# Gated stage of a decoder trunk: three gate chunks ahead of the values, the samples' values in plain numbers, layer norm's factor and bias behind the mixing

## The edit

- PE: the first three gate chunks come ahead of the values, side by side: for each of the eight contraction chunks, all three sums. The fourth gate chunk comes behind the samples' values, the other four stay behind the values of the prompt. The weight tile of chunks 0 to 3 and its quarters move ahead of those of the values (`GU0` is now before `GV0`, and `GU4` holds the last four).
- Samples' values: no longer the third row block of the split product. ACT makes `hs` (eight small copies with a factor), PE makes eight plain products per half into four groups of rows (`gvs`), ACT copies the sum out, a product with `sum4` adds the groups.
- Layer norm: `row_norm` only subtracts and multiplies. The factor `lng` is transposed to a column (`lnT`) and applied when the mixed sums are taken from PSUM (a three-operand instruction in place of the addition). The bias goes through the mixing matrices by eight products more (`shift`), which DVE adds to `b_s`. For the samples' output GpSimd applies factor and bias (`gvo`).
- DVE builds the samples' mixing matrices `wsS` with one instruction in place of eight.

```diff
+    for c in range(3):
+        A.add(("gu", c), "dve")
+    for half in range(2):
+        A.add(("gvs", half), "act")
+    A.add(("gu", 3), "dve")
...
# GpSimd
+        pool.wait_ge(mix_ok, KD)
+        pool.wait_ge(gm_in, 48)
+        link(nc.gpsimd.tensor_tensor(gvo[:], gv[0:NS, 2, :], lng[:], ALU.mult))
+        nc.gpsimd.tensor_tensor(gvo[:], gvo[:], lnb[0:NS, :], ALU.add).then_inc(gvo_ok, 1)
...
# ScalarE
-        heads_before(GV0 + WD - 1)
+        heads_before(GU0 + WD - 1)
         raw_heads(2, "fd", range(4, KD), hT_r)
-        heads_before(GV0 + WD)
+        heads_before(GU0 + WD)
+        for c in range(KD):
+            last = nc.scalar.activation(hs[:, c, :], xT[:, c, NP:T], ACT.Copy, scale=gT[:, 16 + c:17 + c])
+        last.then_inc(hs_ok, 1)
...
-        heads_before(GV0 + QU + WD - 1)
+        heads_before(GU0 + 4)
         act.wait_ge(*B.full(("ssq", 2)))
...
+        heads_before(GV0 + 2)
+        for half in range(2):
+            act.wait_ge(*A.full(("gvs", half)))
+            copy(gv[:, 2, CH * half:CH * half + CH], A.ap(("gvs", half))[:]).then_inc(a_act, 1)
+        for c in range(4):
+            if c == 3:
+                heads_before(GV0 + WD)
+            gelu_of(c)
...
# VectorE, row_norm
-            dve.wait_ge(gm_in, 48)
             for m in range(3):
                 r = ROWS[m]
-                link(v.tensor_scalar(gv[0:r, m, :], gv[0:r, m, :], mv[0:r, m, 0:1], mv[0:r, m, 3:4],
-                                     ALU.subtract, ALU.mult))
+                v.tensor_scalar(gv[0:r, m, :], gv[0:r, m, :], mv[0:r, m, 0:1], mv[0:r, m, 3:4],
+                                ALU.subtract, ALU.mult).then_inc(ln_ok, 1)
                 yield
-                link(v.tensor_tensor(gv[0:r, m, :], gv[0:r, m, :], lng[0:r, :], ALU.mult))
-                yield
-                v.tensor_tensor(gv[0:r, m, :], gv[0:r, m, :], lnb[0:r, :], ALU.add).then_inc(ln_ok, 1)
-                yield
...
+        dve.wait_ge(gm_in, 48)
+        for q in range(2):
+            dve.wait_ge(*A.full(("shift", q)))
+            v.tensor_tensor(bsb[:, 4 * q:4 * q + 4, :], bsb[:, 4 * q:4 * q + 4, :],
+                            A.ap(("shift", q))[:].rearrange("p (g i) -> p g i", g=4), ALU.add).then_inc(a_dve, 1)
+        dve.wait_ge(*A.freed(("shift", 1)))
         for g in range(8):
...
-            v.tensor_tensor(hL[:, g, 0:NP].rearrange("p (c i) -> p c i", c=2),
-                            bank[:, 0:NP].rearrange("p (c i) -> p c i", c=2),
-                            bsb[:, g, :].unsqueeze(1).broadcast_to([P, 2, P]), ALU.add)
+            v.scalar_tensor_tensor(out=hL[:, g, 0:NP].rearrange("p (c i) -> p c i", c=2),
+                                   in0=bank[:, 0:NP].rearrange("p (c i) -> p c i", c=2), scalar=lnT[:, g:g + 1],
+                                   in1=bsb[:, g, :].unsqueeze(1).broadcast_to([P, 2, P]), op0=ALU.mult, op1=ALU.add)
...
# TensorE
-                for m in range(2 if name == "v" else 3):
+                for m in range(2):
...
+        for m in range(3):
+            A.room(pe, ("gu", m))
+            pe.wait_ge(*its_tails_ready(GU0 + m))
+        for c in range(KD):
+            pe.wait_ge(h_tail, 2 * KD + 1 + c)
+            for m in range(3):
+                w_h, w_l = its_heads(GU0 + m), in_tile(GU0 + m, ring_r)
+                read, last = three(A.ap(("gu", m))[:, 0:T], w_h[:, c, :], w_l[:, c, :], hT_r[:, c, :],
+                                   hL_r[:, c, :], c == 0, c == KD - 1)
...
+        sum_of_squares(2)
+        pe.wait_ge(hs_ok, 2)
         for half in range(2):
-            project_tokens_split("gv", half, GV0 + QU * half, hL_r, 2 * KD if half == 0 else None)
-            if half == 0:
-                sum_of_squares(2)
-        pe.wait_ge(ws_in, 16)
+            A.room(pe, ("gvs", half))
+            weights(("gv", half))
+            for c in range(KD):
+                rows = slice(NS * (c % 4), NS * (c % 4) + NS)
+                last = mm(A.ap(("gvs", half))[rows, :], hs[:, c, :], w3(("gv", half))[:, c, :],
+                          start=(c < 4), stop=(c >= 4), skip_group_check=True)
+            last.then_inc(a_full, 1)
+        project_split(("gu", 3), GU0 + 3, hL_r)
+        for half in range(2):
+            project_tokens_split("gv", half, GV0 + QU * half, hL_r)
...
+        for q in range(2):
+            A.room(pe, ("shift", q))
+            for j in range(4):
+                g = 4 * q + j
+                last = mm(A.ap(("shift", q))[:, P * j:P * j + P], lnb[:, P * g:P * g + P], wsT[:, g, :], start=True, stop=True)
+            last.then_inc(a_full, 1)
         pe.wait_ge(ln_ok, 4)
```

More of the change, by code:

```diff
@@ L239, in build @@
     gu = sb("gu", [P, KD, T], stack=gm)
-    lng = sb("lng", [P, D], stack=gm)
+    lng = sb("lng", [NS, D], stack=gm)
+    gvo = sb("gvo", [NS, D], stack=gm)
+    lnrow = sb("lnrow", [8, P], stack=gm)
+    lnT = sb("lnT", [P, 8], stack=gm)
     lnb = sb("lnb", [P, D], stack=gm)
@@ L343, in build @@
     y_half = sem("y_half")
-    hs_ok = sem("hs_ok")
+    hs_ok, gvo_ok, bs_ok = sem("hs_ok"), sem("gvo_ok"), sem("bs_ok")
     ss_zero, ss_ok, ssum_ok, rroot, uT_ok, wrg_ok = (sem(n) for n in
@@ L439, in build @@
         A.add(("wst", q), "act")
-    for c in range(KD):
+    for c in range(4, KD):
         A.add(("gu", c), "dve")
-        if c == 1:
+        if c == 5:
             A.add("wsr", "dve")
+    for q in range(2):
+        A.add(("shift", q), "dve")
     for g in range(8):
@@ L489, in build @@
             stream += [(("fd", half, part), over)]
+    stream += [(("gu", 0), A.full(("gu", 3)))]
     stream += [(("gv", i), A.full(("gv", 2, i))) for i in range(2)]
-    stream += [(("gu", i), A.full(("gu", 4 * i + 3))) for i in range(2)]
+    stream += [(("gu", 1), A.full(("gu", 7)))]
     stream += [(("go", i), A.full(("go", 4 * i + 3))) for i in range(2)]
@@ L514, in build @@
             quarters += [(("fd", half, part), "rows", q) for q in range(min(8, NFB - 8 * part) // 2)]
+    quarters += [(("gu", 0), "cols", c) for c in range(4)]
     for half in range(2):
         quarters += [(("gv", half), "rows", q) for q in range(QU)]
-    quarters += [(("gu", c // 4), "cols", c % 4) for c in range(KD)]
+    quarters += [(("gu", 1), "cols", c) for c in range(4)]
     quarters += [(("go", c // 4), "cols", c % 4) for c in range(KD)]
@@ L522, in build @@
     VQ0 = first_of["v", 0]
-    FD0, GV0, GU0, GO0 = (first_of[t] for t in (("fd", 0, 0), ("gv", 0), ("gu", 0), ("go", 0)))
+    FD0, GU0, GV0, GU4, GO0 = (first_of[t] for t in (("fd", 0, 0), ("gu", 0), ("gv", 0), ("gu", 1), ("go", 0)))
     def in_tile(n, ring=ring):
@@ L1110, in _ @@
                 act.wait_ge(*A.full(("o", u)))
-                hs, i = unit_heads[u], unit_tile[u]
-                nh = len(hs)
-                copy(hT[:, hs[0]:hs[0] + nh, P * i:P * i + P],
+                mine, i = unit_heads[u], unit_tile[u]
+                nh = len(mine)
+                copy(hT[:, mine[0]:mine[0] + nh, P * i:P * i + P],
                      A.ap(("o", u))[:, 0:nh * P].rearrange("p (h t) -> p h t", h=nh)).then_inc(a_act, 1)
@@ L1172, in _ @@
         act.dma_start(wsr[:], a["gm_w_s"][0].rearrange("g i j -> i g j")).then_inc(ws_in, 16)
-        act.dma_start(lng[:], a["gm_ln_g"][0:1, :].broadcast_to([P, D])).then_inc(gm_in, 16)
+        act.dma_start(lnrow[:], a["gm_ln_g"][0].rearrange("(c p) -> c p", p=P)).then_inc(ws_in, 16)
+        act.dma_start(lng[:], a["gm_ln_g"][0:1, :].broadcast_to([NS, D])).then_inc(gm_in, 16)
         act.dma_start(lnb[:], a["gm_ln_b"][0:1, :].broadcast_to([P, D])).then_inc(gm_in, 16)
@@ L1183, in _, with gelu_of @@
         nc.scalar.activation(rt[:], sums[:, 0:T], ACT.Sqrt, bias=epst[:, 0:1], scale=1.0 / D).then_inc(b_act, 1)
+        heads_before(GV0 + 2)
+        for half in range(2):
+            act.wait_ge(*A.full(("gvs", half)))
+            copy(gv[:, 2, CH * half:CH * half + CH], A.ap(("gvs", half))[:]).then_inc(a_act, 1)
+        def gelu_of(c):
+            act.wait_ge(*A.freed(("gu", c)))
+            nc.scalar.activation(gu[:, c, :], gu[:, c, :], ACT.Gelu).then_inc(gelu_ok, 1)
+        for c in range(4):
+            if c == 3:
+                heads_before(GV0 + WD)
+            gelu_of(c)
         for half in range(2):
@@ L1197, in _ @@
         nc.scalar.activation(mv[0:NS, 2, 2:3], mv[0:NS, 2, 1:2], ACT.Sqrt, bias=epst[0:NS, 0:1]).then_inc(lnroot, 1)
[L1198 to L1203, removed]
+        for c in range(4, KD):
+            heads_before(GU4 + c - 3 + WD)
+            gelu_of(c)
         h_heads(mix_ok, 0)
@@ L1220, in _ @@
             heads_before(min(GO0 + m + 1 + WD, GO0 + KD))
+            if m == 4:
+                act.wait_ge(gvo_ok, 1)
+                store(o_gv, gvo[:])
             act.wait_ge(*A.freed(("go", m)))
@@ L1646, in _ @@
             if half == 0:
-                tails_before(GV0 + WD - 1)
-        tails_before(GV0 + QU + WD - 1)
+                tails_before(GU0 + WD - 1)
+        tails_before(GU0 + 4)
```

(71 more changed lines are left out.)

8 lines of the change are left out of this document (5 added, 3 removed).

## The program it belongs to

```python
h = rms_norm(x, g)
u, v = split(gelu(h @ w_in), 2)          # w_in 1024 x 2048: gate u, values v
v = layer_norm(v, ln_g, ln_b)            # over the 1024 columns; v of the samples is an output
ws = w_s * tril(ones)                    # 8 groups, 128 x 128
mixed = einsum('gij,bcjgd->bcigd', ws, vg) + b_s
x = x + (u * mixed) @ w_out
```

## Where the time went without the edit

| | |
|---|---|
| median of 3 runs | 1536.62 us (1536.53 to 1540.98) |
| profiled execution, time | 1536.29 us |
| its span, first to last instruction | 1534.6 us |
| PE busy | 1510.0 us (98%) |
| DVE / ACT / POOL busy | 1209.5 / 979.7 / 166.9 us |

### One profiled run, no edit

The page is one execution under the profiler, slowest core; times in us unless marked ns, Lnnn a source line. Parts: engine busy times, 40 slices in busy tenths (PEclk is TensorE's granted clock), DMA queues, the critical chain, the costliest instruction groups (busy, mean ns, idle before and its releaser), DMA issues.

```text
span 1534.6 us, 21708 instructions
## 1 busy us (share of the span) xinstructions
PE 1510.0 (98%) x8246; PEld 1283.7 (84%) x8246; DVE 1209.5 (79%) x1127; ACT 979.7 (64%) x929; POOL 166.9 (11%) x161
## 2 busy tenths in 40 slices
PE   7999999999999999999999999999999999999998
PEld 5887768999997987888888888888888888888887
DVE  5479665666454958889889888889888888888987
ACT  3344553444345467777777777778777777777775
POOL 2454000000000014801001000000000000100100
PEclk9999999999999999999999999999999999999999
DMA  7366673524655438999999999999999999999990
GB/s 215 120 249 243 241 265 110 178 97 169 230 179 185 150 111 292 375 394 383 395 394 382 395 394 382 395 394 390 386 395 380 377 396 371 379 395 365 371 368 31
DMA packets 199030, 457.30 MB, mean 298 GB/s; under 512 B 12120, under 2 KB 15226, under 8 KB 198970
## 3 DMA queue, kind: packets, MB, share of 16 engines
q1 hardware_dynamic: 190802, 439.34, 77.3%
q0 software_dynamic: 4432, 13.15, 3.1%
q10 hardware_dynamic: 3736, 3.99, 0.8%
HBM read 444.43 MB, written 12.03 MB: 297 GB/s over the span
## 4 chain that ended last, share of the span: by engine, by line
PE 85%; DVE 2%; ACT 0%; issue 0%; DVEq 0%; ACTq 0%
PE bank L1937 18%; PE bank L2401 13%; PE bank L2403 13%; PE bank L2402 13%; PE bank L2415 7%; PE bank L2417 7%; PE bank L2416 7%; PE bank L1924 2%; PE bank L2425 2%; PE bank L2208 1%; PE bank L1932 1%; PE bank L2302 0%; PE bank L2212 0%; DVE ring_r L1360 0%; PE bank L2376 0%
## 5 line engine op out<-in xcount | busy, mean ns | idle before, releaser
L1754 DVE TENSOR_TENSOR wql<-ring,wqh 128x2048 fp32r<-128x2048 f32 x336 | 769.0, 2291 | 108.4 <-ACT wqh L941 108.0
L941 ACT ACTIVATE wqh<-ring 128x2048 fp32r<-128x2048 f32 x336 | 645.0, 1921 | 230.2 <-PE bank L2403 147.9
L2401 PE MATMUL bank<-wqh,xgh 128*128 128x512 f32 x896 | 355.8, 397 | 0.4 <-issue 0.4
L2403 PE MATMUL bank<-wqh,xgl 128*128 128x512 f32 x896 | 350.1, 391 | 0.0
L2402 PE MATMUL bank<-wql,xgh 128*128 128x512 f32 x896 | 349.6, 390 | 0.0
L2403 PEld LDWEIGHTS bank<-wqh,xgl 128*128 128x128 f32 x896 | 168.3, 188 | 35.9
L2401 PEld LDWEIGHTS bank<-wqh,xgh 128*128 128x128 f32 x896 | 168.5, 188 | 34.7 <-issue 0.8
L2402 PEld LDWEIGHTS bank<-wql,xgh 128*128 128x128 f32 x896 | 168.7, 188 | 32.6
L941 ACT ACTIVATE wd<-ring 128x1024 fp32r<-128x1024 f32 x90 | 94.8, 1058 | 129.9 <-PE bank L1937 129.8
L2415 PE MATMUL bank<-wqh,heTh 128*128 128x512 f32 x440 | 171.6, 390 | 0.0
L2417 PE MATMUL bank<-wqh,heTl 128*128 128x512 f32 x440 | 171.5, 390 | 0.0
(11 more groups left out here) (422 smaller groups left out, 2008.6 us busy)
## 6 DMA issues: line engine op xcount, KB each, us to landing
ring<-in_moe_w_gate SPq DMA_DIRECT2D x56, 2048.0 KB, 14.6
ring<-in_moe_w_up SPq DMA_DIRECT2D x56, 2048.0 KB, 14.9
ring<-in_moe_w_down SPq DMA_DIRECT2D x56, 2048.0 KB, 14.6
ring<-in_attn_w_in SPq DMA_DIRECT2D x7, 2048.0 KB, 10.4
ring<-in_ffn_w_gate SPq DMA_DIRECT2D x5, 2048.0 KB, 8.8
ring<-in_ffn_w_up SPq DMA_DIRECT2D x5, 2048.0 KB, 8.0
ring<-in_cache_k SPq DMA_DIRECT2D x16, 512.0 KB, 13.0
ring<-in_cache_v SPq DMA_DIRECT2D x16, 512.0 KB, 5.5
```

The source lines that it names most:

```text
L941: return nc.scalar.activation(dst, src, ACT.Copy)
L1754: return v.tensor_tensor(dst, src, head.bitcast(F32), ALU.subtract)
L2401: mm(bank, xgh[:, k, :], w_h[:, part], start=(k == 0), stop=False)
L2403: last = mm(bank, xgl[:, k, :], w_h[:, part], start=False, stop=(k == KD - 1))
```

## On the chip

About level: a run takes 0.35% more time than it did.

The changed kernel takes 1542.46 us in the median (22 runs), the kernel before 1536.57 us beside it (22 runs). The ratio is 1.0035, with a 95% interval of [1.0027, 1.0043]: 5.4 us slower, between 4.1 and 6.6 (the two medians by themselves are 5.9 apart; the ratio is used throughout). The profiled execution has a span of 1540.9 us, 6.3 more than in the earlier trace rows; the `fd` stage already ended 0.55 us later in it, a difference that no edit explains, so 5.75 us remain for what follows.

What follows compares the result with a forecast made beforehand. PE's list of matmuls and its few gaps bound the kernel (busy 1510.0 of 1534.6 us). List and gaps -4.2, new wait +5.9, clock +1.7 gave +3.4 us: 1539.8 us, range 1535.2 to 1543.0.

Steps and rivals of the forecast that it cites:

- The new wait (g): Before the first three gate chunks, PE waits for the third quarter's tail, 460.49 to 466.4: +5.9 us, bounds 0 and 5.9.
- The clock behind it (h): At PE's restart at 466.4 the clock is at 1.2 GHz: +1.7 us lost, bounds 0 and 3.4.
- rival 3: Clock stays low as long as at 37 to 43 us, or 1.2 GHz comes twice: +5.1 us, chance 0.16.
- The list (a, c, d): PE's matmuls: samples' row block leaves, -11.2 us; samples' products come, +3.7; products with `sum4` come, +2.1.
- `shift` (e): Eight plain products of 128 columns more on PE: 2.6 to 3.8 us, taken as +2.6.
- Gaps before the mixing (b): PE's two gaps before 515.68 and 520.40, ended by DVE's tails, go: -1.47 us.
- The covers: Checks that other work along the stage stays hidden behind PE's list, times without the clock's loss.
- First value quarter: DVE's tail is there at 483.9 and PE wants it at 484.3: a cover of 0.4 us.
- fourth gate quarter: Its head waits for the three chunks' end, about 476.3; head and tail need 2.5 us, covered by squares' sum and samples' products.
- The end of the mixing: DVE's three-operand instructions cost at most 1.6 us more; PE's wait for the last tail is hidden, or 0.2 us.
- GpSimd's two operations: Wanted only at ACT's fifth copy in `go`, with four output chunks of 3.2 us as room: nothing taken.
- 1.2 GHz comes twice: Part of rival 3: the low clock occurs twice, loss 3.4 us or more, total +5.1 us, chance 0.16.

Runs made afterwards that it cites:

- two-chunks order: Changed kernel with two gate chunks side by side and the third behind them: 0.9984 of the kernel before, 7.8 us less than the changed kernel.
- filled gap: Changed kernel with 24 idle 512-column matmuls in PE's gap ahead of the three gate chunks: 1.0020 of the kernel before, 2.3 us less than changed.
- Layer norm's part alone: Kernel before with factor and bias behind the mixing, `shift`, `lnT`, and samples' output on VectorE; values and order as before: 1.0002, no change.
- values' part alone: Changed kernel with two gate chunks first, factor and bias on VectorE ahead of the mixing, no `shift`: 1.0062, 9.5 us slower than the kernel before.

## Afterwards

### Why the prediction was right, and where it missed

The measured time is in the range and on the side that was forecast; the forecast of +3.4 was 2.0 us short of +5.4. The +5.4 is more than the 4.6 us which the prediction took as the least that can be told from no change, a case to which it gave 0.20, though the interval reaches down to 4.1. Step by step:

- **The new wait (g).** Right in place, cause and size. In the changed profile it is 467.05 - 461.04 = 6.0 us (from the start of the last product of `fd` plus one step of 0.13), where 5.9 was forecast, ended by the tail named. The two-chunks order removes it, and with it what hangs on it: 7.8 us against 7.3.
- **The clock behind it (h).** Right, 1.3 us in the profile against 1.7. The filled gap gives 2.3 us, 0.5 to 4.1 if the two intervals are taken as independent, and may hold more than this one stretch; so the runs bear out that there is a cost but not its tenths. The restart after the gap is at 1.2 GHz, as the window of 467.00 to 470.00 shows; with the rule of the Trainium skill, "TensorE: Matmul & The Clock Gate", section "Part 1: The HAM clock gate", that half rate is the idle state, the trace agrees. One reading behind rival 3 was wrong: the products that ran at the low clock from 38.95 us on, twelve of them in 5.43 us, have 288 columns and are not small.
- **The list (a, c, d).** The samples' products take 482.59 - 478.99 = 3.6 us against 3.7, the two products with `sum4` 2.1 as forecast.
- **`shift` (e).** Mis-sized: 526.41 - 524.62 = 1.8 us against 2.6, outside the bounds of 2.6 to 3.8. I split a mixing group by thirds. Two plain products do take 0.64 us from start to start where a small one follows (525.40 - 524.76 above), but eight alike in a row take only 0.22 each. The bound from below was no bound.
- **Gaps before the mixing (b).** Gone, as forecast. Layer norm's part alone shows that this half of the change pays for itself and no more, and the values' part alone shows that the other half needs it: without it PE waits 7.65 us.
- **The covers.** First value quarter, fourth gate quarter, ACT's DMAs and layer norm held. The end of the mixing showed 0.27 us where "hidden, or 0.2" stood.
- **GpSimd's two operations.** This is the step that failed: "I take nothing", with room of four output chunks. I asked who waits for GpSimd, and nobody does early. I did not ask what GpSimd holds while it works. It starts when DVE has written the last product of mixed sum and gate (`hL`), which is the moment at which DVE makes the last two tails, and PE waits for the last of them. That is 1.5 us of gap at 541.92 and 1.5 us at a low clock behind it.

With the measured sizes the sum is -11.2 - 1.5 + 3.6 + 2.1 + 1.8 + 0.15 + 6.0 + 1.3 + 0.27 + 1.47 + 1.5 = +5.5; the profile has 5.75 and the runs +5.4, between 4.1 and 6.6. That the sum and the runs agree to a tenth is luck, since single profiles differ by over 1 us in the clock alone. The rival "1.2 GHz comes twice" came true in its words and nearly in its time (+5.1), but that is luck too: it counted 3.4 us of lost clock, where the profile has 2.8, and its second stretch comes from a gap that I had not named. What stays open is the size of the clock's loss in an execution without a profile.

The order is tied to the samples' products, which is why the values cannot simply come first again: they read the value tiles before DVE overwrites them with their tails, and `hs` needs the last residual. By this argument, which no run tests, some gate work must stand ahead. Two chunks are enough, with no gap; three asked at the start for a quarter that is ready 6 us later. Whether one chunk would do, or three with the third head ahead of the heads and squares in ACT's list, was not tried.

### What to carry to other kernels

A group of products issued side by side asks for all its inputs at once: before widening it, look up in the trace when the last of them was ready, not only whether there is room for it. An operation that reads SBUF and is moved to GpSimd is free only if no instruction of VectorE with two SBUF inputs on the path runs beside it; else give it another time or another engine. A gap on TensorE is to be priced with what the clock does behind it. That cost most here where small matmuls followed, about 7.8 us behind a wait of 7.65.

### What was not expected of the hardware

- GpSimd's multiplication of 32x1024 took 2.50 us where DVE takes 1.21 for the like, and the two DVE tails beside it took 2.98 us in place of 1.05; beside three fills of the same tile, 2.95 us long together, they took 1.05.
- The clock, fallen in a wait of 7.65 us, stayed at 1.2 GHz through 13.7 us of back-to-back plain products of 128 and 32 columns and 3 us of split products of 288. Behind a gap of 6 us and with products of 288 columns it was back after 3.0 us.
- A gap of only 1.5 us, behind one of 0.27, was followed by over 3 us at 1.2 GHz in two profiles and by none in a third; and one kernel, run twice, had a low clock in ten later products in one profile and not in the other.
